# Final stores of a mixture-of-experts layer issued from ScalarE's queue instead of SyncE's

**Profiler page.** The page is one execution under the profiler, slowest core; times in us unless marked ns, Lnnn a source line. Parts: engine busy times, 40 slices in busy tenths (PEclk is TensorE's granted clock), DMA queues, the critical chain, the costliest instruction groups (busy, mean ns, idle before and its releaser), DMA issues. The chain is left out here.

```text
span 1032.3 us, 16849 instructions
## 1 busy us (share of the span) xinstructions
PE 887.6 (86%) x5843; PEld 774.7 (75%) x5855; DVE 483.4 (47%) x1063; ACT 320.6 (31%) x800; POOL 122.5 (12%) x203
## 2 busy tenths in 40 slices
PE   4999999999999999998999799999008999999800
PEld 4999999999787878777989688888007777777600
DVE  4621111112565656566878543332803445554458
ACT  5621111111433433432666443322001222222223
POOL 0000000000000000010000000001163434333200
PEclk9999999999998999898999899999558999999955
DMA  9301111111500000004000412212707999994186
GB/s 266 113 2 42 41 41 41 41 41 47 203 2 0 0 0 0 0 0 163 2 1 0 163 42 82 82 71 103 306 5 253 365 335 320 340 340 143 51 316 232
DMA packets 51707, 118.57 MB, mean 115 GB/s; under 512 B 13969, under 2 KB 23953, under 8 KB 51665
## 3 DMA queue, kind: packets, MB, share of 16 engines
q1 hardware_dynamic: 41872, 100.15, 27.2%
q0 software_dynamic: 9792, 17.86, 5.0%
HBM read 103.00 MB, written 30.71 MB: 130 GB/s over the span
## 5 line engine op out<-in xcount | busy, mean ns | idle before, releaser
L1397 PE MATMUL ps<-wg_hi,xl 128*128 128x256 f32 x576 | 163.3, 284 | 0.0
L1397 PE MATMUL ps<-wg_hi,xh 128*128 128x256 f32 x576 | 163.0, 283 | 0.0
L1397 PE MATMUL ps<-wg_lo,xh 128*128 128x256 f32 x576 | 163.0, 283 | 0.0
L1397 PEld LDWEIGHTS ps<-wg_hi,xl 128*128 128x128 f32 x576 | 110.6, 192 | 0.2 <-issue 0.2
L1397 PEld LDWEIGHTS ps<-wg_lo,xh 128*128 128x128 f32 x576 | 110.6, 192 | 0.0
L1397 PEld LDWEIGHTS ps<-wg_hi,xh 128*128 128x128 f32 x576 | 110.6, 192 | 0.0
L708 ACT ACTIVATE big<-ps,nm 128x384 f32<-128x384 f32 (+7 forms) x72 | 52.1, 723 | 127.5 <-DVE nm L1040 127.1
L1492 PE MATMUL ps<-big 128*128 128x512 f32 (+3 forms) x224 | 88.2, 508 | 0.9 <-DVE big L1032 0.8
L1296 DVE COPY work<-ps 128x512 f32<-128x512 f32 x32 | 22.1, 692 | 122.9 <-PE ps L1708 122.9
L1528 PE MATMUL ps<-fox,big 128*128 x592 | 76.1, 272 | 1.2 <-DVE big L1052 1.2
L1528 PEld LDWEIGHTS ps<-fox,big 128*128 128x128 f32 x592 | 72.7, 194 | 2.9 <-issue 2.8
(11 more groups left out here) (244 smaller groups left out, 1694.7 us busy)
## 6 DMA issues: line engine op xcount, KB each, us to landing
fox<-in_w_gate SPq DMA_DIRECT2D x20, 512.0 KB, 4.7
fox<-in_w_up SPq DMA_DIRECT2D x20, 512.0 KB, 7.7
fox<-in_w_down SPq DMA_DIRECT2D x20, 512.0 KB, 7.2
work<-in_w_in SPq DMA_DIRECT2D x8, 1024.0 KB, 5.4
fox<-y_rows SPq DMA_DIRECT2D x16, 512.0 KB, 6.7
h_rows<-big SPq DMA_DIRECT2D x9, 512.0 KB, 2.6
work<-in_x_prompt SPq DMA_DIRECT2D x8, 512.0 KB, 6.9
fox<-in_w_out SPq DMA_DIRECT2D x1, 4096.0 KB, 12.7
```

Of the source, the lines that this page charges most:

```text
L1397: mm = pe.matmul(out, xs[a](c), ws[b](c), start=(c + k == 0), stop=(c == C - 1 and k == 2))
```

**Timings so far.**

- time, median of 3 runs: 1033.71 us (1033.37 to 1033.99)
- span of the profiled execution: 1032.3 us
- PE busy: 887.6 us (86%)
- DVE busy: 483.4 us (47%)
- ACT busy: 320.6 us (31%)
- last stage, first load issued to end: 985.3 to 1032.3 us
- ACT waiting for stores in the last stage: 18.1 us, 7 times, longest 5.0 us
- store of a tile, issue to landing: 2.6 / 4.4 / 5.1 us (least, median, most)

**Task.**

```python
xp = merge_heads(xp, o_a, o_b, g_fox_out[l], g_swa_out[l], w_out[l])
xp = xp + hier_moe(rmsnorm(xp, g_ffn_norm[l]), *moe_w)
...
y_prompt = rmsnorm(xp, g_final)      # (1, 1024, 1024), float32
y_sample = rmsnorm(xs, g_final)      # (1, 64, 1024), float32
```

**Change tried.** The final stores are issued by ScalarE, each after the norm of the next tile. SyncE issues only the loads, the loads of tile i once tile i-4 is added. The loop of ScalarE over the tiles is written out.

```diff
@@ SyncE
-            def store(i, u):
-                sp.wait_ge(s["f_fin"], i + 1)
-                sp.dma_start(t["y_prompt"].rearrange("a s d -> (a s) d")[ds(i * P, P), :], fin[u]).then_inc(s["f_out_b" if u else "f_out_a"], 16)
-
-            for i in range(4):
-                load_y(i, i, P)
             for i in range(NT):
-                if i + 4 < NT:
-                    sp.wait_ge(s["f_acc"], i * 2 + 2)
-                    load_y(i + 4, i % 4, P if i + 4 < SAMPLE else DEC)
-                if i < SAMPLE:
-                    store(i, i % 2)
-            sp.wait_ge(s["f_fin"], NT)
-            sp.dma_start(t["y_sample"].rearrange("a s d -> (a s) d"), fin[0][0:DEC, :]).then_inc(s["f_out_a"], 16)
+                if i >= 4:
+                    sp.wait_ge(s["f_acc"], i * 2 - 6)
+                load_y(i, i % 4, P if i < SAMPLE else DEC)
             sp.wait_ge(s["f_out_a"], 16 * 5)
             sp.wait_ge(s["f_out_b"], 16 * 4)
@@ ScalarE
+            def store(i, u, rows):
+                act.wait_ge(s["f_fin"], i + 1)
+                dst = t["y_prompt"].rearrange("a s d -> (a s) d")[i * P:(i + 1) * P, :] if rows == P else t["y_sample"].rearrange("a s d -> (a s) d")
+                act.dma_start(dst, fin[u][0:rows, :]).then_inc(s["f_out_b" if u else "f_out_a"], 16)
+
             norm_f(0, 0, P)
-            norm_f(1, 1, P)
-            with act.Fori(1, NP_T // 2) as j:
-                for u in range(2):
-                    norm_f(j * 2 + u, u, P)
-            norm_f(8, 0, DEC)
+            for i in range(NT):
+                if i + 1 < NT:
+                    norm_f(i + 1, (i + 1) % 2, P if i + 1 < SAMPLE else DEC)
+                store(i, i % 2, P if i < SAMPLE else DEC)
```

**Outcome.** Change in run time: +0.87%.

| | before | after |
|---|---|---|
| time, median (lowest to highest) | 1033.84 us (1031.12 to 1038.35), 6 runs | 1043.34 us (1039.12 to 1046.73), 6 runs |
| ratio to before, 95% interval | | 1.0087 (1.006 to 1.0115) |
| time and span of the profiled execution after | | 1040.26 us and 1038.4 us |
| last stage, first addition to end of last scaling | 36.75 us (992.23 to 1028.98) | 43.93 us (991.01 to 1034.94) |
| ScalarE waits for stores in it | 18.1 us, 7 times, longest 5.0 | 25.3 us, 7 times, longest 7.2 |

The kernel became 0.9% slower. The stage begins 1.2 us earlier in the trace of after than in that of before, so in the traced execution nothing was lost ahead of it; it is 7.2 us longer itself.

The account below looks back on a forecast made before the run. VectorE was taken to bound the last stage at 3.91 us a tile; two crowded landings, then five 4.3 us steps, would end scaling near 1034 against 1029.0, 5 us more on 1033.7: 1038.5 us predicted, range 1035 to 1042.5 us.

Parts of the forecast that it names:

- VectorE bounds the last stage at 3.91 us a tile: Last stage: VectorE makes three passes over each 128-row tile and starts a scaling every 3.91 us, with hardly any idle time.
- the earlier loads would remove nothing: Last stage: loads start about 2 us earlier, but no VectorE addition after the first waits for them, so nothing is saved.
- stores could not overlap any more: ScalarE in the last stage: tile i's store follows tile i+1's norm, which awaits tile i-1's store; one landing plus norm per tile.
- two crowded landings at 4 to 5 us: Early last stage, after the first store: two landings among crowded transfers, 4 to 5 us each, delay the norm of tile 3.
- the norm of tile 3 would be done near 1011 us: ScalarE in the last stage: crowded landings put this norm at about 1011 us instead of 1009.4 us.
- the first store at 999.2 us: Start of the forecast's sum in the last stage: the first store goes at 999.2 us, as before.
- 4.3 us for each uncrowded step: Later last stage, per tile: landing 2.62 + norm 1.5 + issue gaps 0.15 = 4.3 us, over VectorE's 3.91 us.
- the last stage 5 us longer: End of the last stage: five 4.3 us steps put tile 8's norm near 1032.5, scaling ending near 1034, against 1029.0 before.
- Its way to the other side: Rival: own-queue stores land in 2.2 us even crowded, 3.9 us a tile, end unchanged at 1033.2 us; within 0.2% had 0.15.

**Why the prediction was right in kind and too small.**

The main cause of the outcome: on ScalarE's instruction stream each store stands behind the norm of the next tile, and that norm waits until the store before has landed, so the stores run one at a time just where transfers land slowest. Their first three landings took 6.93, 5.47 and 3.35 us. With each store but one moved ahead of the next tile's norm (the last, half tile's norm stayed ahead of the store before it), and still issued from ScalarE, the last stage took 38.47 us instead of 43.93 us, against 36.75 us before. The 1.7 us that are left go with the separate queue and the earlier loads: the first store still took 7.03 us there, against 4.7 us before. Leaving out the late loads and keeping the order took it to 36.15 us and the whole kernel back to 1033.69 us, where the kernel before took 1034.66 us on the same chip.

- The prediction said that VectorE bounds the last stage at 3.91 us a tile, and that the earlier loads would remove nothing. Right: after the change the additions still waited for no load but the first. The earlier loads did add something, about 0.9 us to the first store's landing (6.05 us with the loads held back, 6.93 us without).
- It said that stores could not overlap any more, and that the kernel would get slower. Right. The same order put upon SyncE's queue, with none of the stage's transfers issued from ScalarE, made the kernel 1.0046 times as long (1.0024 to 1.0067).
- It sized two crowded landings at 4 to 5 us, so that the norm of tile 3 would be done near 1011 us. This is the step that failed: the term was too small. From the first store at 999.2 us, with two norms and gaps of 1.65 us, 1011 us leaves 4.25 us for each landing, while the first four stores of the kernel before had already taken 4.7, 4.8, 4.6 and 5.1 us. After the change the two took 6.93 and 5.47 us, and a third was crowded too, at 3.35 us. The norm of tile 3 was done at 1013.24 us in a stage that had begun 1.2 us earlier, so 3.5 us later than forecast (22.2 us after the first addition instead of 18.8). The landings of before had been measured in one queue; they did not hold for a store on a queue of its own with the loads about 2 us earlier. With the loads held back to about their old times the first landing was still 6.05 us.
- It took 4.3 us for each uncrowded step: landing, Square, Sqrt and issue gaps. Measured 3.90 us. The store is issued while the Sqrt runs (both start at 1006.21 us), so the Sqrt's 0.30 us are not in the loop, and the gaps are shorter. Five steps at 4.3 us are 21.5 us; from the norm of tile 3 to that of tile 8 it took 20.2 us. This gave 1.3 us back.
- It had the last stage 5 us longer (1034 less 1029.0); it was 7.2 us longer. The difference of 2.2 us is the 3.5 us lost up to the norm of tile 3 less the 1.3 us given back. Time: 1038.5 us was predicted with 1042.5 us as the upper end, and the median was 1043.34 us, 9.5 us above before.
- Its way to the other side, stores that land in 2.2 us in the crowd because they have a queue of their own, was wrong in its sense: the queue of its own went with longer first landings, not shorter.

About 2 us of the difference between the medians (9.5 us) are not seen in the traced stage (7.2 us). The traced execution, at 1040.26 us, was among the shorter of its six, and 7.2 us is inside the interval of the ratio (6.2 to 11.9 us on 1033.8 us). The longer executions show a lower granted clock of TensorE, averaged over the whole span, in shares of full speed: 0.918 in the one of 1046.73 us, 0.927 in the traced one, 0.930 in the one of 1039.12 us. The kernel before spreads in the same way, from 1031.06 us at 0.934 to 1039.49 us at 0.924. In the last stage this clock stood near 0.50 in both kernels. So 6.5 us more of last stage (1046.73 less 1040.26) would have lowered the average by about 0.003 (an estimate: 6.5 x (0.93 - 0.50) / 1040), and it was 0.009 lower. That points to the stages with TensorE's work, ahead of the last one, and not to longer landings. The longer executions were not traced, so this is not shown.

The Trainium skill, page "DMA: Bandwidth & Descriptors", section "Issuing engines are not separate DMA queues", says that transfers started by the scalar, sync or gpsimd engine run on the same 16 DMA engines and interleave. The traces agree in the total: from 1005 to 1010 us the DMA share (the busy share of those 16 engines) was 1.03 with one queue and 1.03 with two, at 395 and 416 GB/s, so the second queue brought nearly no more throughput.

**What to carry to other kernels.**

When a store moves to another engine's stream, write down what that stream waits for ahead of it: a store behind a wait for the previous store's landing makes the stores serial, and the price of a tile becomes a landing plus what the engine does in between. Put the store first and the waiting work after it, except for the last tile, where nothing else fills the time: with the store first for every tile the stage took 40.18 us, with that exception 38.47 us. Here neither was as fast as the kernel before (36.75 us), where SyncE issues a store as soon as its tile is scaled. And price a landing from the busiest stretch that the new schedule makes, with a margin, for it is no constant: in this stage it was 2.6 us with hardly any other transfers and 7 us in the crowd.

**What the runs showed of the hardware that was not expected.**

One store took 6.43 us to land late in the stage. It was in the run with the order of the change in SyncE's queue, issued at 1015.48 us, just ahead of the loads of the half tile (64 rows, 256 KB each) in the same queue. Busy time by stretch in that run (the last two columns are the DMA share and GB/s):

```profile
1018.00:1019.00 1.00, 0.00 (x0) 0.00 (x0) 0.96 (x2) 0.00 (x0) 0.00 (x0) 0.50 0.99 258
1019.00:1020.00 1.00, 0.00 (x0) 0.00 (x0) 0.81 (x1) 0.00 (x0) 0.00 (x0) 0.50 0.94 201
1020.00:1021.00 1.00, 0.00 (x0) 0.00 (x0) 0.00 (x0) 0.00 (x0) 0.00 (x0) 0.50 0.35 86
1021.00:1022.00 1.00, 0.00 (x0) 0.00 (x0) 0.00 (x0) 0.00 (x0) 0.00 (x0) 0.50 0.06 25
```

The rate falls to 25 GB/s before the store is done; a share of 0.06 is about one of the 16 engines at work. The longest landing of the kernel before (5.12 us, issued at 1011.08 us) also has these loads issued right behind it. After the change, with these loads in another queue than the stores, the loads themselves landed in a median of 4.0 us, against 5.7 us before.

The half tile's loads need not be the reason, though. Earlier loads were still under way: the whole tile's load issued at 1011.71 us took 9.5 us to land, until about 1021.2 us, and 1.45 MB moved from 1015.4 to 1022 us, where the store and the two loads behind it are 1 MB. No run isolated this, so its cause stays open.
